# The low part of two down-weight pieces per expert moves from VectorE to GpSimd

## The edit

GpSimd makes the third piece (down) of `wl` for units 8 and 10, counted from 0, of each expert; VectorE skips these. They are counted by a semaphore of their own, `s_wp`, and `low_done` tells for any piece which semaphore and which count say that it is done. The matmuls and the loads wait by it. GpSimd does the two pieces after it has issued the gather for the expert after the next and before it waits for this expert's result to scatter.

```diff
+LATE_LOWS = (8, 10)
...
-        s_go = a.sem("e_go")
+        s_go, s_wp = a.sems("e_go", "e_wp")
...
+        def on_pool(u, k):
+            return k == 2 and u in LATE_LOWS
+
+        def low_done(n, k):
+
+            e, u = divmod(n, NU)
+            if on_pool(u, k):
+                return s_wp, e * len(LATE_LOWS) + LATE_LOWS.index(u) + 1
+            earlier = e * len(LATE_LOWS) + sum(v < u for v in LATE_LOWS)
+            return s_wl, W0 + 3 * n + k + 1 - earlier
...
             def load(e, u):
                 n = NU * e + u
                 sp.wait_ge(s_wh, 3 * n + 3)
-                sp.wait_ge(s_wl, 3 * n + 3)
+                for k in (1, 2):
+                    sp.wait_ge(*low_done(n - RAW, k))
                 load_unit(sp, A, raw, s_raw, e, u)
...
+            def low(e, u):
+
+                n = NU * e + u
+                lo, hi, at = pieces(UNITS[u])[2]
+                to = slice(at, at + hi - lo)
+                pool.wait_ge(s_wh, 3 * n + (W0 + 3))
+                pool.tensor_tensor(wl[:, n % 2, to], raw[:, n % RAW, lo:hi], wh[:, n % 2, to].bitcast(F32),
+                                   ALU.subtract).then_inc(s_wp, 1)
...
-            for e in range(E - 2):
-                affinity(e + 1)
-                gather(e + 2)
-                scatter(e)
-            affinity(E - 1)
-            scatter(E - 2)
+            for e in range(E):
+                for u in LATE_LOWS:
+                    if u <= TURN_AT:
+                        low(e, u)
+                if e < E - 1:
+                    affinity(e + 1)
+                if e < E - 2:
+                    gather(e + 2)
+                for u in LATE_LOWS:
+                    if u > TURN_AT:
+                        low(e, u)
+                if e < E - 1:
+                    scatter(e)
...
+                if on_pool(u, k):
+                    return
                 dve.wait_ge(s_wh, 3 * n + (W0 + k + 1))
...
-                pe.wait_ge(s_wl, 3 * n + (W0 + half + 1))
+                pe.wait_ge(*low_done(n, half))
...
-                pe.wait_ge(s_wl, 3 * n + (W0 + 3))
+                pe.wait_ge(*low_done(n, 2))
```

More of the change, by code:

```diff
@@ L2011, in _ @@
             sp.wait_ge(s_wh, 3 * NU * E + 3)
-            sp.wait_ge(s_wl, 3 * NU * E + 3)
+            for k in (1, 2):
+                sp.wait_ge(*low_done(NU * E - RAW, k))
             sp.wait_ge(s_sc, 16 * (E - 1))
```

## What the kernel has to compute

```python
def expert_choice_ffn(h, w_router, w_gate, w_up, w_down):
    ...
    aff, idx = lax.top_k(probs.T, cap)
    xe = t[idx]
    hid = jax.nn.silu(jnp.einsum("ecd,edf->ecf", xe, w_gate)) * jnp.einsum("ecd,edf->ecf", xe, w_up)
    ye = jnp.einsum("ecf,efd->ecd", hid, w_down) * aff[..., None].astype(h.dtype)
    out = jnp.zeros_like(t).at[idx.reshape(-1)].add(ye.reshape(-1, d))
```

## Where the time went without the edit

| what | value |
|---|---|
| time, median of 3 | 2610.12 us |
| the profiled execution's own time | 2609.22 us |
| its span | 2607.3 us |
| TensorE busy | 2528.8 us (97%) |
| VectorE busy | 2198.2 us (84%) |
| ScalarE busy | 1537.9 us (59%) |
| GpSimd busy | 340.4 us (13%) |
| VectorE's subtractions for `wl` (528) | 1194.1 us, 2290 ns each |
| 1700 to 1900 us: TensorE, VectorE, GpSimd busy | 200.00, 184.23, 11.09 us |
| 1700 to 1900 us: DMA share, rate | 0.97, 375 GB/s |
| chain that ended last | PE 58%, DVE 1% |

### One profiled run, no edit

How to read it: one execution, slowest core, us unless ns; L and a number is a source line. 1 busy time by engine, 2 the same in 40 slices (tenths; PEclk the granted TensorE clock), 3 DMA queues, 4 the chain that set the end, 5 groups by cost and what they waited for, 6 DMA issues and landing times.

```text
span 2607.3 us, 33788 instructions
## 1 busy us (share of the span) xinstructions
PE 2528.8 (97%) x13129; PEld 1965.9 (75%) x13129; DVE 2198.2 (84%) x2467; ACT 1537.9 (59%) x1773; POOL 340.4 (13%) x412
## 2 busy tenths in 40 slices
PE   6999999999999999599999999999999999999997
PEld 6898899989988887377777777767767677777765
DVE  5889888988886344899999999999999999999997
ACT  3444444444435121477777777777777777777775
POOL 0322333233420000000000000000000000000000
PEclk9999999999999999799999999999999999999999
DMA  4233223322347343799999999999999999999995
GB/s 156 76 110 123 96 94 108 131 91 97 131 137 264 125 157 139 299 384 373 381 375 376 381 370 376 381 372 376 377 379 375 373 381 372 375 382 369 372 379 209
DMA packets 71949, 705.30 MB, mean 271 GB/s; under 512 B 9600, under 2 KB 13824, under 8 KB 49264
## 3 DMA queue, kind: packets, MB, share of 16 engines
q1 hardware_dynamic: 48480, 629.05, 62.1%
q0 software_dynamic: 13952, 55.55, 6.8%
q10 hardware_dynamic: 9360, 18.55, 1.9%
HBM read 669.45 MB, written 33.67 MB: 270 GB/s over the span
## 4 chain that ended last, share of the span: by engine, by line
PE 58%; DVE 1%; issue 0%; ACT 0%; POOL 0%; ACTq 0%; DVEq 0%; PEldq 0%; POOLq 0%
PE p_gu L2259 38%; PE p_y L2286 19%; PE p_h L2271 1%; PE p_x L2297 0%; DVE wl L2155 0%; DVE raw L2215 0%; DVE raw L2220 0%; ACT wh L2077 0%; PE p_x L2333 0%; POOL ssqf L2063 0%; ACT raw L2133 0%; DVE xl L2161 0%; DVE xl L2208 0%; ACT xh L2127 0%; POOL rstdf L2064 0%
## 5 line engine op out<-in xcount | busy, mean ns | idle before, releaser
L2155 DVE TENSOR_TENSOR wl<-raw,wh 128x2048 fp32r<-128x2048 f32 x528 | 1194.1, 2290 | 117.8 <-ACT wh L2077 107.9
L2077 ACT ACTIVATE wh<-raw 128x2048 fp32r<-128x2048 f32 x528 | 991.0, 1912 | 247.2 <-PE p_y L2286 224.5
L2259 PE MATMUL p_gu<-wh,xh 128*96 128x512 f32 x1408 | 566.4, 402 | 2.9 <-DVE xl L2161 2.9
L2259 PE MATMUL p_gu<-wh,xl 128*96 128x512 f32 x1408 | 555.8, 395 | 0.0
L2259 PE MATMUL p_gu<-wl,xh 128*96 128x512 f32 x1408 | 553.3, 393 | 0.0
L1043 PE MATMUL pp<-h_hi,wx_hi 128*128 128x256 f32 (+1 forms) x864 | 306.6, 355 | 3.5 <-DVE zs L1461 3.0
L2259 PEld LDWEIGHTS p_gu<-wl,xh 128*96 128x96 f32 x1408 | 227.5, 162 | 100.2
L2259 PEld LDWEIGHTS p_gu<-wh,xh 128*96 128x96 f32 x1408 | 227.7, 162 | 91.4 <-DVE wl L2155 3.2
L1043 PE MATMUL pp<-h_hi,wx_lo 128*128 128x256 f32 (+1 forms) x864 | 293.6, 340 | 0.0
L1043 PE MATMUL pp<-h_lo,wx_hi 128*128 128x256 f32 (+1 forms) x864 | 292.4, 338 | 0.0
L2259 PEld LDWEIGHTS p_gu<-wh,xl 128*96 128x96 f32 x1408 | 227.6, 162 | 83.2
(11 more groups left out here) (280 smaller groups left out, 3706.5 us busy)
## 6 DMA issues: line engine op xcount, KB each, us to landing
raw<-in_w_e SPq DMA_DIRECT2D x176, 3072.0 KB, 11.0
w_raw<-in_w_x SPq DMA_DIRECT2D x48, 512.0 KB, 3.5
dec<-acs POOLq DMA_DIRECT2D x48, 512.0 KB, 4.9
w_raw<-in_w_g SPq DMA_DIRECT2D x24, 512.0 KB, 3.4
g_tab<-gx POOLq DMA_DIRECT2D x8, 1152.0 KB, 6.0
w_raw<-in_w_s SPq DMA_DIRECT2D x16, 512.0 KB, 3.7
gx<-fo ACTq DMA_DIRECT2D x16, 384.0 KB, 2.7
ys<-yt ACTq DMA_DIRECT2D x14, 384.0 KB, 2.7
```

Source lines behind the costliest of these rows:

```text
L2077: act.activation(wh[:, n % 2, at:at + hi - lo], raw[:, n % RAW, lo:hi], ACT.Copy).then_inc(s_wh, 1)
L2155: dve.tensor_tensor(wl[:, n % 2, to], raw[:, n % RAW, lo:hi], wh[:, n % 2, to].bitcast(F32), ALU.subtract).then_inc(s_wl, 1)
L2259: mm = pe.matmul(p_gu[n % 2][0:SLOTS, 0:w], xx[:, side, k * SLOTS:(k + 1) * SLOTS], ww[:, n % 2, k * w:(k + 1) * w], start=(k == 0 and i = ...
```

## On the chip

New time over old: 1.0097, so slower.

The changed kernel takes 2635.51 us, the median of 4 runs (2634.84 to 2636.47), against 2610.37 us for the kernel before (4 runs): ratio 1.0097, 95% interval 1.0085 to 1.0109. It is slower by 25 us, 0.79 us for each of the 32 pieces that moved.

A forecast was written before the change was run, and what follows sets the result against it. TensorE was taken to bound the kernel, so removing 73 us from VectorE buys nothing; interference stalls of 0 to 10 us in all, taken as 2 us, gave 2612 us, range 2606 to 2632.

The forecast's parts named there:

- the likeliest case: Whole kernel: time within 0.2% of before, chance 0.54; stall of 0 to 0.3 us, 32 times, taken as 2 us.
- the size of GpSimd's operation: GpSimd's moved subtraction of 2048 elements a partition: about 3.6 us, up to 4.0, estimated from 0.61 for 256, 1.04 for 512.
- the prediction's own sum: GpSimd's subtraction starts at 1710.4, ends near 1714.1 to 1714.5; VectorE's next pair, due 1713.59, starts 0.5 to 0.9 us late.
- the predicted slack: VectorE's hidden values end at 1718.86, TensorE turns them at 1719.56: 0.7 us to spare in the unit shown.
- The interference: VectorE's operation with two SBUF inputs waits out GpSimd's: 0.5 to 0.9 us late, stalling TensorE 0 to 0.3 us, 32 times.
- the removal buys nothing: Taking 32 subtractions of 2.29 us, 73 us in all, off VectorE gains nothing, since that time isn't on the path.
- the later raw buffer does no harm: The raw buffer comes free about 1.5 us later than before, which the third buffer should cover.
- The way to the slow side: GpSimd needs 5 us; each event stalls TensorE about 1.2 us, 32 times: 2648 us. Slower by over 0.2% had chance 0.40.

## Afterwards

### Why the prediction was wrong

The prediction was 2612 us with a range of 2606 to 2632, no change as the likeliest case; the kernel took 2635.51 us, slower by 25 us.

**The main cause of the measured outcome** is that GpSimd's subtraction takes 4.63 us and, while it runs, VectorE's next subtraction can't. VectorE comes up 1.5 us before GpSimd is done and loses 1.4 us of it (3.67 us in the trace for an operation of 2.29). About 0.6 us of that is taken up by the time VectorE had to spare before TensorE needs its results, and TensorE waits for the other 0.8 us, 31 times. With GpSimd's subtraction alone left out and every wait of the change kept, the kernel took 2610.12 us against 2610.68 for the kernel before: that one operation is the whole loss.

**The step that failed** was the size of GpSimd's operation. The prediction drew a line through two rows of the mixer, 0.61 us for 256 elements a partition and 1.04 us for 512, and put 2048 at 3.6 us, at most 4.0 (1.04 doubled twice is even 4.2). It took 4.63. The rows were of another operation on other operands; the same subtraction on 512 elements took 1.28 us, not 1.04, and on 1024 took 2.40.

The error was small, 0.6 to 1.0 us, but it fell where VectorE's slack, the time it has to spare, was used up: from there every tenth of a microsecond costs 31 x 0.1 = 3.1 us. Two runs bear that out: 1.37 us more on VectorE's next two subtractions cost 0.79 us a piece in the change, and 1.64 us more cost 1.07 with GpSimd's subtraction cut into four. With GpSimd subtracting only half of each piece (2.40 us) the two engines never met, and the kernel took 2610.09 us. That a wait within the slack costs nothing is argued and not shown; no run has one.

With 4.63 us in the prediction's own sum, GpSimd ends at 1710.4 + 4.6 = 1715.0, 1.4 us after VectorE's next two subtractions come up at 1713.59, which is 0.7 us beyond the predicted slack of 0.7 and 22 us in all; measured were 25. A slip made no difference: a delay of at most 0.9 us less 0.7 is a stall of 0.2 us and not the 0.3 that the prediction wrote.

The Trainium skill, GPSIMD Engine Reference, section Elementwise — side-by-side cycle accounting, gives 4497 ns for GpSimd's two-input float32 addition on 2048 elements, against 2293 on VectorE. For the subtraction the traces show 4628 ns, 3% more, and 2290 ns. With the page's 4497 ns the sum above would come to about 19 us, an estimate.

**The interference was foreseen, and its rule held.** The prediction took it from four VectorE operations with two SBUF inputs that were stretched beside a GpSimd operation, and let VectorE wait until GpSimd ends. The runs hold that up and narrow it. With three memsets in place of GpSimd's subtraction, 5.55 us in which it only writes, VectorE was not stretched and the time was 2610.48 us. With the subtraction cut into four instructions, the two engines alternated and the kernel took 2644.94 us. A VectorE operation with one input in PSUM ran through in 0.36 us beside GpSimd's 4.63. The Trainium skill, SBUF — State Buffer, section Who interferes with whom, says the same: a VectorE instruction with two SBUF inputs contends with a GpSimd instruction that reads SBUF, not with one that only writes it. The prediction looked at one result of VectorE alone, the hidden values; TensorE's first wait was for the low part of gate and up, which had 0.9 us to spare.

**That the removal buys nothing was right.** With the 32 subtractions taken off VectorE and put nowhere, the kernel took 2610.12 us. VectorE was busy for 92% of the stretch from 1700 to 1900 us in the kernel before, but in the unit read its hidden values were ready 0.7 us before TensorE took them.

**That the later raw buffer does no harm was right.** It came free 2.4 us later and not 1.5, since GpSimd's duration was too short in that sum as well, and the loads landed 12.3 us after their issue in place of 11.0. With the three memsets it came free later still and the loads took 12.2 us, and the kernel still took 2610.48 us.

**The way to the slow side that the prediction named** was this very one, a GpSimd operation of 5 us with a stall of 1.2 us an event and 2648 us in all. The outcome lies between it and the likeliest case. This way should have had more weight, and the range, which ended at 2632 us, should have reached it: the slack was nearly right (0.7 us read, about 0.6 by the two runs with a loss), and the duration beside it was the term known worst.

### What to carry to other kernels

Before work goes from a busy engine to an idle one, ask whether the busy engine's time is on the path; here 73 us of it were worth nothing. Work on GpSimd that reads SBUF isn't beside VectorE but in turn with it, one whole instruction at a time: it is surely free only if it ends before VectorE wants its next operation with two SBUF inputs, as the half piece did, and cutting it into pieces may let it in a second time. Where a sum compares a slack with a duration, a duration stretched from smaller shapes of another operation is the weakest term; put the range around it.

### What the runs showed of the hardware

- A wait for the shared reads is booked as busy time: VectorE's subtraction shows 3.67 us in place of 2.29 and GpSimd's 96x1 copy 2.25 us in place of 0.20, with no idle time for the wait itself. A group's mean that rises (2290 to 2374 ns) is the sign on the page.
- GpSimd's subtraction scales with its length, 1.28 us for 512 elements a partition, 2.40 for 1024 and 4.63 for 2048, at 2048 twice VectorE's 2.29. Its memset of 2048 elements takes 1.81 us, and VectorE's two subtractions beside it kept their 4.50 us.
- With work waiting on both engines, neither kept the reads for two instructions in a row: GpSimd's last quarter got in between two subtractions that VectorE had ready one behind the other. Seen from GpSimd, an operation that comes up while VectorE subtracts waits for that one subtraction: the short copy behind the three memsets took 2.18 us and ended with it.
